# Mixture of experts in a transformer step: the sixth weight unit of each expert loaded straight into the ring, without a landing buffer and GpSimd's copies

### What is the reference?

```python
def moe(h, p):
    logits = xt @ p['w_router'] + p['b_router']          # 320 tokens, 32 experts
    topv, topi = lax.top_k(logits, 4)
    wts = softmax(topv)
    ...
    def run(tok, w, e):                                  # tokens of one expert
        gu = xpad[tok] @ p['w_gu'][e] + p['b_gu'][e]     # 1024 -> 2048
        gate = minimum(gu[:, :1024], 7.0)
        up = clip(gu[:, 1024:], -7.0, 7.0)
        act = (up + 1.0) * gate * sigmoid(1.702 * gate)
        return (act @ p['w_down'][e] + p['b_down'][e]) * w[:, None]   # 1024 -> 1024
    ...                                                  # sum over each token's 4 experts
```

### Which lines change?

The landing buffer is no longer filled and the copies are gone. `LANDED_APART` is empty, so unit 5 is treated like unit 4: SyncE waits until the last block of the expert before has read the place, and requests the load into the ring; TensorE waits for the load and not for copied pieces. The loops over landings run over nothing.

```diff
-LANDED_APART = (5,)
+LANDED_APART = ()
 LANDINGS = len(LANDED_APART)
...
-            pool.wait_ge(tables, 1)
-            with pool.Fori(1, NE) as e:
-                before = pool.value_load(ints[0:1, bass.ds(e + (AT_BLOCKS - 1), 1)], min_val=1,
-                                         max_val=MAX_BLOCKS)
-                filled = nc.snap(16 * e, [mybir.EngineType.Pool])
-                for i, n in enumerate(LANDED_APART):
-                    pool.wait_ge(unit_landed[moe_slot[n]], landed_base[n] + 16)
-                    pool.wait_ge(unit_read[n], before)
-                    pool.wait_ge(landing_filled[i], filled)
-                    for piece in range(PIECES):
-                        part = slice(UNIT // PIECES * piece, UNIT // PIECES * (piece + 1))
-                        pool.tensor_copy(ring[:, moe_slot[n], part], landing[i][:, part])\
-                            .then_inc(piece_moved[i], 1)
...
             expert_weights(slice(0, 1), None)
-            sp.wait_ge(*full("h2", 2, 1))
-            fill_landing(0, slice(1, 2))
             sp.wait_ge(*drained("cum"))
             expert_weights(slice(1, 2), sp.value_load(ints[0:1, AT_BLOCKS:AT_BLOCKS + 1], min_val=1,
                                                       max_val=MAX_BLOCKS))
-            second = sp.value_load(ints[0:1, AT_ORDER + 2:AT_ORDER + 3], min_val=0, max_val=NE - 1)
-            for i in range(LANDINGS):
-                sp.wait_ge(piece_moved[i], 2 * PIECES)
-                fill_landing(i, bass.ds(second, 1))
             sp.wait_ge(tables, 1)
             with sp.Fori(2, NE - 1) as e:
...
-                after = sp.value_load(ints[0:1, bass.ds(e + (AT_ORDER + 1), 1)], min_val=0, max_val=NE - 1)
                 expert_weights(bass.ds(this, 1), before)
                 for i in range(LANDINGS):
                     sp.wait_ge(piece_moved[i], PIECES * e + PIECES)
```

### What does the profiler show before the change?

The page is one execution under the profiler, slowest core; times in us unless marked ns, Lnnn a source line. Parts: engine busy times, 40 slices in busy tenths (PEclk is TensorE's granted clock), DMA queues, the critical chain, the costliest instruction groups (busy, mean ns, idle before and its releaser), DMA issues.

```text
span 1514.3 us, 40901 instructions
## 1 busy us (share of the span) xinstructions
PE 1303.1 (86%) x16325; PEld 723.1 (48%) x16326; DVE 668.8 (44%) x1470; ACT 218.4 (14%) x495; POOL 197.2 (13%) x255
## 2 busy tenths in 40 slices
PE   5988989999999899979996997696669877879795
PEld 3446656466766445435453543353325434435352
DVE  2444557446554444525443452343314524225255
ACT  2135532312102200000000000000000000000002
POOL 2021410000202021111211111111112111110201
PEclk8999989999998799989998998798869989889897
DMA  9775992940493698799999999999999978996962
GB/s 335 257 233 182 372 401 77 386 160 1 125 374 129 277 404 374 314 430 427 428 429 429 423 422 425 425 404 427 428 418 405 419 324 370 412 429 265 428 283 119
DMA packets 66532, 506.24 MB, mean 334 GB/s; under 512 B 6640, under 2 KB 6760, under 8 KB 39636
## 3 DMA queue, kind: packets, MB, share of 16 engines
q1 hardware_dynamic: 58900, 482.30, 78.1%
q0 software_dynamic: 7584, 23.33, 4.7%
HBM read 500.48 MB, written 5.11 MB: 334 GB/s over the span
## 4 chain that ended last, share of the span: by engine, by line
PE 64%; DMA 14%; issue 7%; DVE 6%; SPq 2%; POOL 2%; ACT 2%; POOLq 1%; ACTq 0%; DVEq 0%
PE psum L580 60%; DMA ring<-in_w_gu 13%; POOL ring L2553 2%; PE psum L817 2%; ACT region L2098 1%; DMA ring<-in_w_in 1%; DVE region L2016 1%; SPq L2613 1%; DVE rstd L1732 1%; DVE region L1337 1%; DVE small L1522 0%; PE psum L849 0%; DVE region L1994 0%; SPq L2646 0%; SPq L2645 0%
## 5 line engine op out<-in xcount | busy, mean ns | idle before, releaser
L580 PE MATMUL psum<-ring,region 128*32 128x256 f32 (+3 forms) x11392 | 733.1, 392 | 136.8 <-DMA ring<-in_w_gu 129.8
L580 PEld LDWEIGHTS psum<-ring,region 128*32 128x32 f32 (+2 forms) x11392 | 390.9, 115 | 449.3 <-DMA ring<-in_w_gu 148.6
L580 PE MATMUL psum<-region 32*128 32x320 f32 (+11 forms) x2722 | 245.3, 422 | 9.7 <-DVE region L1844 2.5
L2553 POOL COPY ring<-region 128x1024 f32<-128x1024 f32 x124 | 123.7, 1041 | 864.6 <-PE psum L580 864.6
L1994 DVE TENSOR_TENSOR region<-region,psum 128x1280 f32<-128x1280 f32 x110 | 161.4, 1467 | 119.3 <-PE psum L580 119.3
L2098 ACT ACTIVATE region<-psum 128x512 f32<-128x512 f32 (+10 forms) x173 | 77.8, 455 | 742.5 <-PE psum L580 650.0
L1874 DVE TENSOR_SCALAR region<-psum,region 128x320 f32<-128x320 f32 x55 | 30.3, 551 | 342.8 <-PE psum L580 342.8
L580 PEld LDWEIGHTS psum<-region 128*32 128x32 f32 (+6 forms) x2722 | 98.4, 137 | 132.1 <-issue 87.3
L580 PE MATMUL psum<-region,ring 128*128 128x320 f32 x576 | 161.2, 436 | 0.1
L580 PEld LDWEIGHTS psum<-region,ring 128*128 128x128 f32 x576 | 108.0, 190 | 46.8 <-issue 4.3
L2408 ACT ACTIVATE region<-region 128x256 f32<-128x256 f32 x54 | 22.5, 417 | 321.5 <-DVE region L2016 321.5
(11 more groups left out here) (354 smaller groups left out, 765.1 us busy)
## 6 DMA issues: line engine op xcount, KB each, us to landing
ring<-in_w_gu SPq DMA_DIRECT2D x128, 2048.0 KB, 11.7
ring<-in_w_down SPq DMA_DIRECT2D x33, 2048.0 KB, 10.1
region<-in_w_down SPq DMA_DIRECT2D x31, 2048.0 KB, 9.4
ring<-in_w_in SPq DMA_DIRECT2D x11, 2048.0 KB, 19.4
ring<-in_cache_k SPq DMA_DIRECT2D x64, 256.0 KB, 4.3
ring<-in_cache_v POOLq DMA_DIRECT2D x64, 256.0 KB, 5.8
ring<-in_w_ada SPq DMA_DIRECT2D x8, 2048.0 KB, 13.3
ring<-in_w_ada SPq DMA_DIRECT2D x8, 1024.0 KB, 14.4
```

Source lines behind the costliest of these rows:

```text
L580: return pe.matmul(out, lhsT, rhs, start=start, stop=stop, skip_group_check=True)
L2553: pool.tensor_copy(ring[:, moe_slot[n], part], landing[i][:, part])\
```

### What were the times without the change?

| what | before |
|---|---|
| median of 3 runs | 1521.2 us (1515.08 to 1524.36) |
| profiled execution, time and span | 1515.99 us, 1514.3 us |
| TensorE busy | 1303.1 us (86%) |
| VectorE, ScalarE busy | 668.8 us (44%), 218.4 us (14%) |
| GpSimd busy | 197.2 us (13%), of which 123.7 us are the 124 copies at 1041 ns |
| TensorE idle before the expert matmuls, ended by a `w_gu` load | 129.8 us |
| bytes moved | 506.24 MB, mean 334 GB/s |
| granted clock, mean | 0.928 |

### Did it help?

New time over old: 1.007, so slower.

Over 20 runs each the changed kernel took a median of 1528.62 us (1518.1 to 1538.41) and the kernel before 1519.7 us (1506.09 to 1524.99). The ratio over all runs is 1.007, with an interval of 1.0047 to 1.0093: slower by about 11 us (the medians alone lie 8.9 us apart).

A forecast was written before the change was run, and what follows sets the result against it. Two bounds were taken to alternate: TensorE on experts with several blocks, the DMA engines on runs of short ones. Sooner requests and removed copies counted nothing, small waits perhaps 0 to 3 us, giving 1521 us, range 1504 to 1537.

The forecast's parts named there:

- That is in time by 0.9 us: In the stretch shown, unit 5 lands by about 1001.2 us and the next block wants it at about 1002.1 us.
- perhaps 0 to 3 us of small waits: Whole kernel: no gain to speak of, and possibly 0 to 3 us lost to small waits from unit 5's shorter lead.
- the stretch of the forecast: Stretch where unit 1 landed at 981.6 us and the next block began at 996.78 us; unit 5 judged 0.9 us early.
- only stand longer in the queue: Next expert's requests come about 4 us sooner without copies, but the queue still holds earlier units; counted as nothing.
- The two full windows of the prediction: Between the copies' end and the next requests, DMA engines moved 426 and 451 GB/s at full share, so were not idle.
- nothing for the copies themselves, since GpSimd limits nothing: Removing GpSimd's copies (3.99 us) was itself counted as no gain, because GpSimd does not limit the kernel.
- The strongest way to slower: Lead too short at 13 chain DMA waits, TensorE waiting some 1.5 us each: about 20 us, 1541 us; slower by over 1%: 0.11.

### Why was the prediction wrong?

**The main cause.** The kernel became slower because TensorE now waits for unit 5, the second half of an expert's down weights, in the block that follows the first of an expert: 12 waits, 11.6 us, longest 1.8 us, where there was none before. With that wait alone taken away, all loads left as they were, the kernel took 1511.4 us instead of 1528.6, and its ratio to the kernel before was 0.9962 instead of 1.007. So the waits cost some 16 to 17 us of time, and the rest of the change gives back some 6 to 9 us (the smaller figure by the ratio, the larger by the medians); the net is the loss that was measured.

**"That is in time by 0.9 us", and "perhaps 0 to 3 us of small waits".** This is the step that failed. The arithmetic was right for the one stretch that it was read from, and that stretch was not typical. There the trace grants TensorE a mean of 0.71 of its clock from 981.58 us on: 96 matmuls took 7.53 us. The same 96 matmuls take 5.39 us at the full clock. Count from the landing of unit 1: unit 5 comes four loads of 4.9 us later, 19.6 us; TensorE, with 5.4 us for the 96 matmuls and then a block (14.75 us in the trace of before) less the 1.77 us that it spends on unit 5, wants it after 18.4 us. It is late by 1.2 us, and the trace after the change shows 1.14 to 1.16 us at each of the four restarts at full clock that a block of the same expert follows (wait ends at 856.29, 946.04, 1157.51 and 1321.79 us). At the six such restarts where the 96 matmuls took 7.1 to 7.6 us there was no wait for unit 5; the stretch of the forecast is one of them (985.87 us after the change, 7.15 us). A TensorE that runs fast wants its data early; a slack read where it runs slow is too large.

**What the prediction did not look at: the stretches in which TensorE is the limit.** It worked out its margin for one stretch after a wait on the DMA engines alone. But where several experts with more than one block follow each other, unit 5 is requested when its place is read and wanted 14.75 - 1.77 = 13.0 us later. The 14.75 us are the time from the end of one block's down product to the end of the next in the trace of before (start us, us, instructions):

```profile
989.05 0.45 PE L580 MATMUL psum<-hmT 96*128 96x320 bf16 x2
...
1003.80 0.45 PE L580 MATMUL psum<-hmT 96*128 96x320 bf16 x2
```

After the change the request took longer than that to land behind unit 4's, as in these lines of the chain that ended last (start us, us, what):

```profile
722.15 13.41 DMA ring<-in_w_down
...
782.87 13.74 DMA ring<-in_w_down
```

There were seven such experts: the load took 13.2 to 14.0 us and TensorE waited 0.43 to 1.16 us (wait ends at 571.12, 601.57, 705.26, 735.61, 765.98, 796.65 and 1187.66 us). At two more, where the load took 11.8 and 12.9 us, there was no wait. The twelfth wait, 1.8 us at 1500.08 us, is the very last down product, which has no units 0 and 1 ahead of it and so wants unit 5 sooner still. The rows for this stood in the profile of before: a load of `w_down` into the ring landed 10.1 us after its request (median on the page), one more unit behind it adds 4.9, and unit 4 is read, and so can be requested, 1.8 us ahead of unit 5. That is 13.2 us against 13.0.

**Requests that come about 4 us sooner "only stand longer in the queue", counted as nothing.** This was too small by some 8 us. Two kernels without the wait for unit 5, which differ only in whether SyncE waits for idle copies ahead of its request, took 1510.0 and 1517.8 us, 0.9942 and 1.0002 of before. Yet at most experts the sentence holds: in the traces of these two the request for unit 5 leaves 4.4 us later with that wait, and at 24 of 31 experts the load lands no later for it. At the other seven it lands 0.25 to 1.93 us later, 4.5 us in all, and the waits for `w_gu` grow by 3.0 us (128.0 to 131.0). The two full windows of the prediction (426 and 451 GB/s at 962 and 966 us) showed that the queue was not dry in that stretch; they did not show that no request comes late elsewhere. The traces do not account for the whole of the gain: of the 6.7 us between them, 3.3 us lie ahead of the experts, where these two kernels do the same (TensorE's 3000th matmul starts at 511.0 and 514.3 us).

**"... nothing for the copies themselves, since GpSimd limits nothing."** This held. With the copies put back idle the kernel without the wait took 1510.0 us, 0.9942 of before, and without them 1511.4 us, 0.9962 of before. In the trace of before, VectorE's addition of an SBUF and a PSUM operand takes 0.49 us beside a running copy (at 958.88 us) and 0.49 us without one (at 1004.99 us). The Trainium skill, on the page "SBUF — State Buffer", section "Who interferes with whom", says that a VectorE instruction with at most one SBUF input, outside of the two-port modes, does not contend with GpSimd; this pair of durations agrees.

**The strongest way to slower was named with its mechanism**, a lead too short by some 1.5 us at each of the 13 places where the chain of before shows a DMA wait, 20 us in all. Twelve waits and some 17 us came of it. That the sums lie so close is partly luck: the waits are 1.0 us each on average, only four of them follow such a DMA wait, and ahead of the other eight TensorE had not just stood for a load. It was given a chance of 0.11 as a loss over 1%; the mechanism was what happened, and the gain of the sooner requests is why the net stayed at 0.7%.

**What stays open.** The waits in the trace add up to 11.6 us, and taking them away saved 16 to 17 us. With unit 5 read first the waits for `w_down` grew by 36.0 us and the time by 59 us, so in both cases a microsecond of wait went with about 1.5 us of time. In the second case the pages show where most of the rest is: 5.4 us more waits for `w_gu` (134.4 against 129.0) and 16.8 us more of busy time on TensorE (1321.0 against 1304.2), at a lower mean granted clock (0.919 against 0.93). In the first case they show 2.8 us of waits for `w_gu` (129.0 against 126.2) and 3.3 us of busy time (1304.2 against 1300.9). That the waits lowered the clock is not shown: with idle copies added and the wait for unit 5 kept, a trace had the same 11.7 us of waits for `w_down` and only 1296.5 us of busy time.

### What carries over to other kernels?

Before a prefetched buffer is given up, set the time from request to landing, with what is queued ahead of it, against the time from when its place comes free to when it is next wanted, and do it for every kind of stretch: after a stall, in the run of back-to-back blocks, at the last one. Take the consumer's pace at its full clock, since a stretch with part of it at half rate flatters the margin. If the lateness is a small part of one load, cutting that load in two, with a wait for each half, won the time back here (1516.7 us against 1528.6), without the extra buffer and its copies.

### What was not expected of the hardware?

Requests that left 4.4 us later changed the landing of the load at only 7 of 31 experts, and still the kernel with the late requests was slower by some 8 us of 1518; where all of that arises stays open. And a slow TensorE hid a late load: after waits of 9.1 to 11.2 us for weights the 96 matmuls from unit 1 on took 5.39 us at four places and 7.1 to 7.6 us at seven, and the 1.8 us or so that the slower ones gave the next load were just enough for it to arrive in time.
